# A two-layer hybrid decoder trunk: layers written out, x and weights laid out by partition, squares and retention products rearranged

**Profile.** The page is one execution under the profiler, slowest core; times in us unless marked ns, Lnnn a source line. Parts: engine busy times, 40 slices in busy tenths (PEclk is TensorE's granted clock), DMA queues, the critical chain, the costliest instruction groups (busy, mean ns, idle before and its releaser), DMA issues.

```text
span 2647.5 us, 53927 instructions
## 1 busy us (share of the span) xinstructions
PE 2603.3 (98%) x19754; PEld 2570.5 (97%) x19754; DVE 1485.6 (56%) x2387; ACT 1249.3 (47%) x2229; POOL 173.0 (7%) x235
## 2 busy tenths in 40 slices
PE   7999999999999999999999999999999999999997
PEld 6999999999999999999999999999999999999997
DVE  6566665555555555554445666655555555545555
ACT  4455555544444444444444555554444444444443
POOL 4200002100000000000020000120000000000000
PEclk9999999999999999999999999999999999999998
DMA  6666666555555555555555666565555555555554
GB/s 213 205 196 190 190 189 184 174 164 163 164 160 172 162 163 166 165 162 166 163 186 172 194 200 198 168 190 169 158 169 164 166 166 159 167 159 166 164 167 140
DMA packets 426419, 459.03 MB, mean 173 GB/s; under 512 B 16341, under 2 KB 414957, under 8 KB 426352
## 3 DMA queue, kind: packets, MB, share of 16 engines
q1 hardware_dynamic: 407488, 404.38, 49.6%
q0 software_dynamic: 14880, 48.39, 6.0%
q10 hardware_dynamic: 3984, 5.37, 0.6%
HBM read 436.18 MB, written 27.54 MB: 175 GB/s over the span
## 4 chain that ended last, share of the span: by engine, by line
PE 66%; issue 31%; DVE 2%; POOLq 1%; DMA 0%; DVEq 0%; ACT 0%; SPq 0%; POOL 0%; ACTq 0%
PE ps L987 20%; PE ps L989 20%; PE ps L991 20%; PE ps L1217 1%; PE ps L1226 1%; PE ps L1154 1%; DVE xg_lo L666 0%; PE ps L1175 0%; DMA raw<-w_in 0%; DVE w_lo L654 0%; PE ps L1004 0%; PE ps L1205 0%; POOLq L1301 0%; POOLq L1303 0%; DVE x_res L965 0%
## 5 line engine op out<-in xcount | busy, mean ns | idle before, releaser
L654 DVE TENSOR_TENSOR w_lo<-raw,w_hi 128x512 fp32r<-128x512 f32 x1572 | 1061.2, 682 | 890.2 <-ACT w_hi L368 871.6
L368 ACT ACTIVATE w_hi<-raw 128x512 fp32r<-128x512 f32 x1572 | 964.4, 621 | 1115.3 <-PE ps L991 1095.1
L987 PE MATMUL ps<-xg_hi,w_hi 128*128 128x288 f32 x4224 | 1261.7, 299 | 19.0 <-DVE w_lo L654 14.9
L991 PE MATMUL ps<-xg_hi,w_lo 128*128 128x288 f32 x4224 | 1248.2, 296 | 0.0
L989 PE MATMUL ps<-xg_lo,w_hi 128*128 128x288 f32 x4224 | 1247.5, 295 | 0.0
L987 PEld LDWEIGHTS ps<-xg_hi,w_hi 128*128 128x128 f32 x4224 | 795.4, 188 | 28.9 <-DVE w_lo L654 15.7
L989 PEld LDWEIGHTS ps<-xg_lo,w_hi 128*128 128x128 f32 x4224 | 795.6, 188 | 0.6
L991 PEld LDWEIGHTS ps<-xg_hi,w_lo 128*128 128x128 f32 x4224 | 795.4, 188 | 0.0
L989 PE MATMUL ps<-cat_lo,w_hi 128*128 128x288 f32 x1024 | 303.0, 296 | 0.0
L991 PE MATMUL ps<-cat_hi,w_lo 128*128 128x288 f32 x1024 | 301.7, 295 | 0.0
L987 PE MATMUL ps<-cat_hi,w_hi 128*128 128x288 f32 x1024 | 301.3, 294 | 0.0
(11 more groups left out here) (199 smaller groups left out, 1199.1 us busy)
## 6 DMA issues: line engine op xcount, KB each, us to landing
raw<-w_gate_up SPq DMA_DIRECT2D x352, 512.0 KB, 3.6
raw<-w_in SPq DMA_DIRECT2D x178, 512.0 KB, 3.6
raw<-w_down SPq DMA_DIRECT2D x160, 512.0 KB, 3.7
raw<-w_o SPq DMA_DIRECT2D x64, 512.0 KB, 4.2
st<-state POOLq DMA_DIRECT2D x16, 1024.0 KB, 9.2
new_rs<-st POOLq DMA_DIRECT2D x16, 1024.0 KB, 7.1
raw<-w_down SPq DMA_DIRECT2D x32, 256.0 KB, 2.9
yT<-x_res ACTq DMA_DIRECT2D x4, 576.0 KB, 3.1
```

The costliest lines, as they stand in the source:

```text
L368: nc.scalar.activation(w_hi[q][:, 0:n, :], raw[s][:, n * (j % 2):n * (j % 2) + n, :], ACT.Copy).then_inc(hi_ready[q], 1)
L654: nc.vector.tensor_tensor(w_lo[q][:, 0:n, :], raw[s][:, n * (j % 2):n * (j % 2) + n, :], w_hi[q][:, 0:n, :].bitcast(F32), ALU.subtract).th ...
L987: nc.tensor.matmul(out, w_hi[q][:, t, cols], x_hi[:, x, :], start=(k == 0), stop=False, skip_group_check=True)
L991: ins = nc.tensor.matmul(out, w_lo[q][:, t, cols], x_hi[:, x, :], start=False, stop=(k == kts - 1), skip_group_check=True)
```

**Timings so far.**

| | before |
|---|---|
| median of three runs | 2648.11 us (2645.88 to 2649.38) |
| the profiled execution's own time | 2649.07 us |
| its span | 2647.5 us |
| PE busy | 2603.3 us, 98% |
| DVE busy | 1485.6 us, 56% |
| ACT busy | 1249.3 us, 47% |
| POOL busy | 173.0 us, 7% |
| w_hi on ACT (L368), mean of one | 621 ns |
| w_lo on DVE (L654), mean of one | 682 ns |
| DMA | 173 GB/s mean over the span |

**Reference program.**

```python
D_MODEL = 2048; SEQ = 256; DEPTH = 2; DEC_BATCH = 8; DEC_SEQ = 4      # 256 + 32 = 288 tokens
SWA_HEADS = 8; SWA_KV_HEADS = 2; SWA_HEAD_DIM = 128; RET_HEADS = 4; RET_KEY_DIM = 256; D_FF = 5632

for l in range(DEPTH):                       # once for the prompt, once for the 8 x 4 new tokens
    xn = _rmsnorm(h, norm_mix[l])
    q_s, k_s, v_s, q_r, k_r, v_r, g_r = _project(xn, w_in[l], pos)
    o_swa = _swa_attend(...)                 # window 128, sinks, relative bias
    o_ret, st = _retention(...)              # chunks; state 256 x 256 for each head and batch
    h = _mix_out(h, o_swa, o_ret, g_r, w_o[l])
    h = _ffn(h, norm_ffn[l], w_gate_up[l], w_down[l])
y = _rmsnorm(h, norm_final)

def _retention_chunk(state, q, k, v):
    s = jnp.einsum('bnhd,bmhd->bhnm', q, k) * dmask[None]
    o = jnp.einsum('bhnm,bmhv->bnhv', s, v)
    o = o + jnp.einsum('bnhd,bhdv->bnhv', q, state) * q_decay[None, :, :, None]
    new_state = (jnp.exp(C * lg)[None, :, None, None] * state
                 + jnp.einsum('bmhd,bmhv->bhdv', k * k_decay[None, :, :, None], v))
    return new_state, o
# in _mix_out: o_ret = o_ret * lax.rsqrt(jnp.mean(o_ret * o_ret, axis=-1) + EPS), then times silu(g_r)
```

**Change tried.**

- The loop over the two layers is written out on every engine but SyncE and GpSimd; loops inside a layer stay.
- x and the weights are rearranged on the host, so that one partition's part of a DMA is contiguous. x comes in five pieces and not four; the gains are loaded through ScalarE's queue.
- The squares of the first layer's x are made by ScalarE behind the first splits of round 1 and added by VectorE; GpSimd no longer does either. In every second pair of x tiles ScalarE first writes the scaled x to a buffer, from which both xg_hi and xg_lo are made.
- K is copied from PSUM unscaled and multiplied by 1/std later; the sum of squares is taken after round 1 and not inside it.
- In each head group the new tokens' inner product of retention is made in 128 rows, masked, and joined with the state's product to one product; VectorE adds the values to the stacked state product for it. GpSimd adds the two halves of the squared outputs, so that the group norm needs one matmul and not two.

```diff
+X_PIECES = ((0, 2), (2, 4), (4, 8), (8, 12), (12, 16))
...
 sync:
-            sp.dma_start(gains[:], gainsT).then_inc(gains_loaded, 16)
             load_x(sp, 0)
-                    src = view[:, bass.ds(layer, 1), kt:kt + sizes[s], bass.ds(col, PAIR)]
+                    block, t = kt // 4, kt % 4
+                    src = w[bass.ds(layer, 1), bass.ds(n, 1), block:block + 1, :, t:t + sizes[s], :]
...
 scalar:
-            for i in range(4):
-                act.wait_ge(x_loaded[i], 16)
-                pair_hi(4 * i, 0)
-                split(0, i, i + 1)
-                pair_hi(4 * i + 2, 0)
+            def first_pair(j):
+                act.wait_ge(x_loaded[piece_of(j)], 16)
+                if j % 2 == 0:
+                    pair_hi(2 * j, 0)
+                    return
+                own = setup_xg[:, j - 1:j + 1, :]
+                for c in range(2):
+                    nc.scalar.activation(setup_xg[:, j - 1 + c, :], x_res[:, 2 * j + c, :], ACT.Copy,
+                                         scale=gains[:, 0, 2 * j + c:2 * j + c + 1])
+                act.drain()
+                nc.scalar.activation(xg_hi[:, 2 * j:2 * j + 2, :], own, ACT.Copy).then_inc(xg_hi_ready, 1)
+            def first_squares(i):
+                part = slice(4 * i, 4 * i + 4)
+                nc.scalar.activation(setup_squares[:, part, :], x_res[:, part, :], ACT.Square).then_inc(sq_ready, 2)
+            for j in range(8):
+                first_pair(j)
+                split(0, j, j + 1)
+            split(1, 0, 2)
+            first_squares(0)
+            split(1, 2, 4)
+            first_squares(1)
+            split(1, 4, 5)
+            first_squares(2)
+            split(1, 5, 6)
+            first_squares(3)
...
-            with act.Fori(0, DEPTH) as layer:
+            for layer in range(DEPTH):
-                split_on(r0, LEAD + 1, 6)
+                if layer > 0:
+                    split(r0, LEAD + 1, 8)
+                    split(r0 + 1, 0, 6)
+                split(r0 + 1, 6, 8)
+                split(r0 + 2, 0, 4)
                 rms("rms_mix", layer)
...
-                    nc.scalar.activation(vr_tok_s[:], bank("vr_copies", PAIR, NS), ACT.Copy)
...
 vector:
-            for i in range(4):
-                lo_of_pair(4 * i, 0, 2 * i)
-                split(0, i, i + 1)
-                lo_of_pair(4 * i + 2, 0, 2 * i + 1)
-            nc.vector.tensor_tensor(setup_squares[:, 3 * KT // 4:, :], x_res[:, 3 * KT // 4:, :],
-                                    x_res[:, 3 * KT // 4:, :], ALU.mult).then_inc(sq_ready, KT // 2)
+            for j in range(8):
+                if j % 2 == 0:
+                    lo_of_pair(2 * j, 0, j)
+                else:
+                    dve.wait_ge(xg_hi_ready, j + 1)
+                    nc.vector.tensor_tensor(xg_lo[:, 2 * j:2 * j + 2, :], setup_xg[:, j - 1:j + 1, :],
+                                            xg_hi[:, 2 * j:2 * j + 2, :].bitcast(F32),
+                                            ALU.subtract).then_inc(xg_ready, 1)
+                split(0, j, j + 1)
...
-                evacuate(kT[:], 0, r0).then_inc(acc_read[0], 1)
+                split(r0 + 1, 0, 3)
+                multiplied(dve, r0)
+                nc.vector.tensor_copy(kT[:], acc[0]).then_inc(acc_read[0], 1)
...
+                reciprocal_std("rms_mix", layer)
+                nc.vector.tensor_tensor(kT[:], kT[:], over_pair(rstd[:]), ALU.mult)
                 dve.drain().then_inc(qkv_ready, 1)
...
+                    inner = ret_sT[:, NP + P:]
+                    nc.vector.tensor_tensor(inner, bank("ret_s", NS, P, NP + P),
+                                            table("decay_s")[:, bass.ds(g * NS, NS)], ALU.mult)
...
-                    nc.vector.tensor_tensor(ret_sT[0:NS, NP + P:], bank("ret_s", NS, NS, NP + P),
-                                            table("decay_s", NS)[:, bass.ds(g * NS, NS)],
-                                            ALU.mult).then_inc(bank_read[BANK_OF["ret_s"]], 1)
+                    dve.drain()
+                    nc.vector.tensor_tensor(inner, inner, table("fold"),
+                                            ALU.add).then_inc(bank_read[BANK_OF["ret_s"]], 1)
                     split(r + 3, 3, 5)
                     dve.wait_ge(v_hi_ready, done + 1)
+                    nc.vector.scalar_tensor_tensor(state_o[:], bank("vr_copies", PAIR), table("v_rows"), state_o[:],
+                                                   ALU.mult, ALU.add).then_inc(o_stacked, 1)
...
 tensor:
-            pe.wait_ge(setup_done, 1)
-            pe.wait_ge(setup_loaded, 48)
-            pe.wait_ge(setup_consts, 16)
-            nc.tensor.matmul(ps[0:HEADS, 4, 0:XLEN], ...)   # now between rounds 0 and 1
-            nc.tensor.matmul(ps[:, 5, 0:DEPTH], ...)
...
                 in_pair(r0, 0, 0, first=True)
-                in_pair(r0 + 1, 1, 0, 0, 2)
+                in_pair(r0 + 1, 1, 0)
                 pe.wait_ge(sq_added, layer * 16 + 8 + 1)
                 sum_partitions("rms_mix", layer, [sq_acc[:]])
-                in_pair(r0 + 1, 1, 0, 2, 6)
+                in_pair(r0 + 2, 0, 1, 0, 4)
                 pe.wait_ge(qkv_ready, layer * 6 + 1)
...
-                        ins = nc.tensor.matmul(bank("ret_s", NS, NS, NP + P), k_rot[:, d, NP:T], q_rot[:, d, NP:T],
+                        ins = nc.tensor.matmul(bank("ret_s", NS, P, NP + P), k_copies[:, d, :], q_rot[:, d, NP:T],
...
-                    pe.wait_ge(v_hi_ready, done + 1)
+                    pe.wait_ge(o_stacked, done + 1)
...
-                        nc.tensor.matmul(bank(name, NS, P, NP), state_o[:, dims], table("fold"), start=False,
-                                         stop=False, skip_group_check=True)
-                        is_filled(nc.tensor.matmul(bank(name, NS, P, NP), vr_tok_s[:, dims],
-                                                   ret_sT[0:NS, NP + P:], start=False, stop=True,
+                        is_filled(nc.tensor.matmul(bank(name, NS, P, NP), state_o[:, dims], ret_sT[:, NP + P:],
+                                                   start=False, stop=True,
...
-                    pe.wait_ge(o_squared, done + 1)
-                    sum_partitions("gnorm", layer, [rot_tmp[:, v, :] for v in range(2)], g)
+                    pe.wait_ge(o_summed, done + 1)
+                    sum_partitions("gnorm", layer, [rot_tmp[:, 0, :]], g)
...
 gpsimd: (the squares and adds of the setup are gone)
+                    pool.wait_ge(o_squared, done + 1)
+                    steady(pool)
+                    nc.gpsimd.tensor_tensor(rot_tmp[:, 0, :], rot_tmp[:, 0, :], rot_tmp[:, 1, :], ALU.add)
+                    pool.drain().then_inc(o_summed, 1)
```

More of the change, by code:

```diff
@@ L72 @@
                   ("head_rows", P), ("cos", T), ("sin", T), ("decay", RH * NP), ("qdecay", RH * NS), ("decay_s", RH * NS),
-                  ("kdecay_s", RH), ("own_rows", DB), ("own", 4 * NS), ("fold", NS)):
+                  ("kdecay_s", RH), ("own_rows", DB), ("own", 4 * NS), ("fold", NS), ("v_rows", 1)):
     TABLES[_name] = (_at, _at + _n)
@@ L181, in hybrid_trunk @@
         vr_tok = over("vr_tok", [P, 2, PAIR])
-        vr_tok_s = over("vr_tok_s", [NS, PAIR])
         k_stack = over("k_stack", [P, PAIR], F32R)
@@ L196, in hybrid_trunk @@
         setup_squares = nc.alloc_sbuf_tensor_at("setup_squares", [P, KT, T], F32, offset=scratch0)
+        setup_xg = nc.alloc_sbuf_tensor_at("setup_xg", [P, KT // 2, T], F32, offset=scratch0 + KT * T * 4)
         setup_hot = nc.alloc_sbuf_tensor_at("setup_hot", [33, XLEN + HEADS + DEPTH], F32, offset=at[0])
@@ L226, in hybrid_trunk @@
         gains_loaded = sem("gains_loaded")
-        x_loaded = [sem(f"x_loaded{i}") for i in range(4)]
+        x_loaded = [sem(f"x_loaded{i}") for i in range(len(X_PIECES))]
         raw_loaded = [sem(f"raw_loaded{s}") for s in range(4)]
@@ L263, in hybrid_trunk @@
         o_squared = sem("o_squared")
+        o_summed = sem("o_summed")
+        o_stacked = sem("o_stacked")
         cat_hi_ready = sem("cat_hi_ready")
@@ L317, in load_x, with piece_of, load_round @@
         def load_x(e, i):
-            e.dma_start(x_res[:, 4 * i:4 * i + 4, :],
-                        xT.rearrange("(t p) n -> p t n", p=P)[:, 4 * i:4 * i + 4, :]).then_inc(x_loaded[i], 16)
+            a, b = X_PIECES[i]
+            e.dma_start(x_res[:, a:b, :], xT[:, a:b, :]).then_inc(x_loaded[i], 16)
+        def piece_of(pair):
+            return next(i for i, (a, b) in enumerate(X_PIECES) if a <= 2 * pair < b)
         @block.sync
         def _(sp):
-            sp.dma_start(gains[:], gainsT).then_inc(gains_loaded, 16)
             load_x(sp, 0)
-            def load_round(r, w, layer, col, kt0=0, sizes=FULL, chunks=4):
-                view = w.rearrange("l (t p) n -> p l t n", p=P)
+            def load_round(r, w, layer, n, kt0=0, sizes=FULL, chunks=4):
                 kt = kt0
@@ L341, in _ @@
                 for n, col in enumerate((IN_K, IN_V)):
```

(141 more changed lines are left out.)

3 lines of the change are left out of this document (2 added, 1 removed).

**Forecast.** TensorE, busy for 98% of the span, was taken to bound the kernel, so only its work and waits count. Sum: 2648.1 - 7 + 1 - 7.7 + 1.5 = 2636 us, with a range of 2628 to 2643 us.

**Effect.** New time over old: 0.9895, so faster.

The changed kernel took 2620.40 us (median of four runs, 2618.75 to 2621.68) beside 2648.74 us (2645.88 to 2650.52) for the kernel before on the same chip: a ratio of 0.9895, 95% interval 0.9882 to 0.9907. It is 28.3 us faster. The forecast was 2636 us, at 2628 at the lowest, so the direction was right and the size was less than half of what came.

What follows compares the result with a forecast made beforehand.

Steps and rivals of the forecast that it cites:

- the new order of the weights in DRAM: Weight loads: no gain expected behind the start, since the loads land ahead of their use there.
- The start: First round: seven of eight pieces end near 24 us, against 31.2 us before; 7 us saved.
- the moved setup matmuls: Start: two setup matmuls now stand in TensorE's stream and take back 1 us of the gain.
- the split at 30.58 us: Start, kernel before: taken as the split of the first round's last piece, ending at 30.58 + 0.61 = 31.2 us.
- The end of the round: Start: first product at about 11 us, then about 1.8 us per piece at ScalarE's pace; seven end near 24 us.
- GpSimd beside VectorE: Start: four xg_lo operations of VectorE take 8.40 us while GpSimd squares and adds x beside them.
- The written-out layers: Loop over the layers: writing it out was said to bring nothing worth a term.
- The groups: Eight head groups: 0.96 us saved in each, 7.7 us in all, before 1.5 us for side work.
- The output product: Each head group: the separate state product leaves, two calls of 0.24 us.
- The gnorm product: Each head group: one of two gnorm products leaves, saving half of 0.97 us.
- the 1.5 us for longer side work: Head groups: total cost of VectorE's longer work ahead of the o products and GpSimd's add ahead of gnorm.
- The rival: GpSimd's add or VectorE's masked add late; TensorE waits some 2.5 us eight times, about 2655 us; chance of slower 0.04.

**Why the prediction was too small.**

The change made the kernel 28.3 us faster, from 2648.7 to 2620.4 us, where 12.1 us were forecast. Three separate causes make up most of it. Squares of x kept off GpSimd at the start: with the old way alone put back into the changed kernel (three quarters of the squares and all adds on GpSimd, the last quarter on VectorE) it took 8.6 us longer. Shorter retention products in each head group: put back alone they cost 10.2 us. Layer loops written out on TensorE, ScalarE and VectorE: done alone on the kernel before this saved 7.2 us. That is 26.0 of the 28.3 us. The reordered setup, the smaller first pieces of x and the late scaling of K weren't tried alone. From the first layer's first state product (a block of 32 products in a head group) to the second layer's, 1.4 us are left that neither the groups nor the loops account for; two kernels alike in that stretch differed by 0.9 us, and no run shows a step behind the rest.

- That TensorE bounds the kernel, and that only its work and its waits count, was right. It was busy for 98% of the span before and 99% after.
- That the new order of the weights in DRAM would bring nothing behind the start was right, and no gain shows at the start either: with the old order of x and weights the changed kernel took 2620.3 us, against 2620.4 us. The DMA's mean share was near 0.54 in the long feed-forward stretches on both sides, and the loads are ahead of their use. The Trainium skill, page DMA: Bandwidth & Descriptors, section Specifications, puts the size from which a transfer runs at line rate at 512 bytes. The runs of 1 KB of a weight row were above that already, and the two equal times do not speak against it, though with the DMA at 0.54 they would show only a large loss.
- The start was forecast at 7 us less 1 us for the moved setup matmuls. It gave 11.6 us. The failed step is a misread row: the split at 30.58 us, within the second row below, was taken as the last of the first round. VectorE's timeline and the chain of the kernel before:

```profile
29.23 1.35 DVE L691 TENSOR_TENSOR setup_squares<-x_res 128x1152 f32<-128x1152 f32 x1
30.50 2.48 DVE L654 TENSOR_TENSOR w_lo<-raw,w_hi 128x512 fp32r<-128x512 f32 x4
...
41.06 0.48 PE ps L1004 x2
```

VectorE splits four of the round's eight half pieces, then makes its share of the squares, and only then comes the fifth. TensorE did not wait again between 31.5 and 60 us. The first sum over partitions, at 41.06 us, stands behind two half pieces of the second round, 24 matmuls of 0.13 us, so the first round ended at 41.06 - 3.2 = 37.9 us. After, it ended at 24.7 us, 13.2 us sooner; the moved setup matmuls took 1.05 us of that. The end of the round was forecast well, near 25 us, but by two errors that cancel: the first product came at 8.2 us where 11 us was forecast, and the eight half pieces took 16.5 us, 2.1 us each, where 1.8 us was assumed. ScalarE's two waits for x, 0.75 and 0.92 us, are about that difference. The point that this end was measured against was the wrong one.
- What slowed that round was named rightly, GpSimd beside VectorE, and the run with the squares put back shows it directly: xg_lo took 2.63 us and not 0.76 us, w_lo 3.11 us and not 0.68 us, and each ended about half a microsecond behind the GpSimd operation that had begun first. The Trainium skill, page SBUF — State Buffer, section Who interferes with whom, states that a VectorE instruction with two SBUF inputs and a GpSimd instruction that reads SBUF share a port that is held for a whole instruction. By that rule each of these VectorE operations waits for GpSimd's to end and then runs its own 0.7 us, and the trace agrees within 0.2 us.
- "The written-out layers bring nothing worth a term" was wrong, and it was the largest omission. The jump back of the layer loop made TensorE idle for 3.91 us, and the matmuls behind it ran at 0.24 us and not 0.13 us for some 4.5 us, with a granted clock of 0.55 and 0.77 in the windows there. In the kernel before it is one row of the chain that ended last, and one row of TensorE's waits: 3.9 us put down to "issue", which is time in which the engine waited for nothing that the profile shows. With the loop written out on TensorE alone the layer became 3.1 us shorter, and TensorE then waited 2.05 us for w_lo: ScalarE had stopped 1.96 us at its own jump and loaded a table behind it. With all three written out it was 5.7 us shorter. What the engines do during the jump isn't shown.
- The groups were forecast at 0.96 us each, less 1.5 us in all for longer side work: 6.2 us. From one group's state product to the next they gave 1.41 us in layer 1 and 1.36 us in layer 2, 11.1 us. The output product was mis-sized: the forecast took the state product's 0.24 us a call, and left out that the 32-row product of the new tokens goes too. By the starts of TensorE's instructions the two took 0.57 us a call, and the joined product takes 0.14 us. That is 0.43 us a call, 0.86 us a group, and the run with these products alone put back says 0.91 us. The Trainium skill, page TensorEngine Tiling (Array Packing), section Key Properties, states that a change of tiling mode drains the engine; a product of 32 rows between products of 128 is such a change if the small one is run in a tile. The starts agree in sign: the state product took 0.24 us ahead of the 32-row product and 0.14 us where a 128-row one follows. That it is this rule, and not another cost of the small product, was not tested by itself.
- The gnorm product was sized rightly: half of 0.97 us was forecast, and by the starts of the instructions the sum took 0.27 us and not 0.75 us. But a group became only 0.32 us shorter by it. The other 0.16 us, 1.3 us in eight groups, were lost behind it, where TensorE waits up to 0.25 us for w_lo at the attention products. With all the old retention products put back the profile lists no wait of TensorE from 150 to 350 us; with one gnorm product and GpSimd's add, and the rest as of old, it lists three, of 0.8 us in all.
- So the 1.5 us for longer side work was near in size, but not where it was looked for. TensorE did not wait for VectorE's masked add ahead of the output products, nor for GpSimd's add, which ran from 149.46 to 150.25 us in the first group, while TensorE asked for its sum at 158.72 us. The rival, a wait of 2.5 us for one of them in each group, had 8 us of slack against it at GpSimd's add. In the changed kernel TensorE's only waits from 130 to 345 us were for w_lo, 0.8 us in all.

**What to carry to other kernels.**

In a kernel where one engine is busy for 98% of the span, look at the idle that no other engine ended, too: a loop's jump can be one, and with the slow matmuls behind it, it cost more here (5.0 us, without what the head groups gained) than its idle (3.9 us). Write such a loop out on every engine of the chain: on TensorE alone it made the layer 3.1 us shorter and not 5.7 us, since the next engine's jump took the place of the first. Keep GpSimd from reading SBUF beside two-input VectorE operations that TensorE waits for. Size a small matmul by the start of the one behind it, together with its neighbours, and count where a row stands in its round before its time is put into a sum. When an engine that bounds the kernel becomes faster, look at what it catches up with: here a third of the gnorm product's gain went into a wait for w_lo.

**What the runs showed of the hardware.**

At the very start of the changed kernel the granted clock of the profile and the pace of the matmuls don't agree. Its chain that ended last has 288-column matmuls 0.24 us apart from 8.79 us up to 13.83 us, and then 0.13 us apart. The windows there (busy time and instructions of PE, granted clock, DMA share, GB/s) say:

```profile
8.00:10.00 2.00, 1.78 (x7) 1.00 0.78 131
10.00:12.00 2.00, 2.00 (x10) 1.00 1.04 414
```

288 columns in 0.24 us are 1.2 GHz, the lower of the two levels, while the granted clock reads 1.00. So at the start the pace is to be read from the matmuls' starts.

Not every idle of TensorE was followed by a lower clock. A wait of 2.05 us left the granted clock at 1.00 in the kernel with TensorE's loop alone written out, and the idle of 3.91 us in the kernel before was followed by 0.55.

The same loads land at different times from run to run: the first w_hi, which waits for the first weight piece, stood at 6.72, 7.17, 8.76 and 9.06 us in four kernels with the same first loads. The first group's state product differed by no more than 1.3 us among the four kernels whose squares are off GpSimd (132.53 to 133.78 us), so about a microsecond of any difference at the start is not the change's.
